# Moving the value products of a pair of attention units from the even slot to the odd slot of a TensorE schedule

## The chip, the cores and the metric

The kernel runs on one core of one Trainium2 chip. The metric is the device time of one execution in microseconds (us). A few figures below come from one profiled execution of the program; the other times are of executions without the profiler.

## The reference, cut to what matters

One layer of a mixer: a combined input projection feeds a gated short convolution and a stick-breaking attention, for a prompt of 1024 tokens and for 8 sequences of one new token each with 4096 cached tokens. The part that the change touches is the attention of the prompt:

```python
def _stick_breaking(q, k, v, b_sb, q_pos, k_pos):
    z = jnp.einsum('bqhd,bkhd->bhqk', q, k).astype(jnp.float32) * (HEAD_DIM ** -0.5)
    z = z + b_sb.astype(jnp.float32)[None, :, None, None]
    mask = k_pos[None, :] < q_pos[:, None]
    log_keep = jnp.where(mask, jax.nn.log_sigmoid(-z), 0.0)
    after = lax.cumsum(log_keep, axis=3, reverse=True) - log_keep
    a = jnp.where(mask, jnp.exp(jax.nn.log_sigmoid(z) + after), 0.0)
    return jnp.einsum('bhqk,bkhd->bqhd', a.astype(v.dtype), v)
```

There are 8 heads of 64 channels. All matrices are float32.

## The kernel before, in words

**Groups.** The 8 heads are worked on two at a time, in four passes that the code calls groups: one written out for g = 0, then a loop over g = 1 to 3. Each engine (TensorE, VectorE, ScalarE, GpSimd and SyncE for DMA) has its own program, and they meet at semaphores. Within a group every program is cut into slots, `t` = 0 to 31 (to 33 on TensorE). Nothing but the order in which the code is written sets the order of an engine's work.

**Units.** Slots 0 to 7 project queries, keys and values. From slot 8 on the attention runs over 24 units, `u = t - 8`. A unit is one head, one tile of 128 queries and a block of 1 to 4 key tiles; units 2n and 2n+1 are the two heads of the same tiles and are called a pair here. `UNITS` lists them. For each unit, in this order:

- `scores(u)` on TensorE, for both units of a pair in the even slot: products of `kT` and `qT`, each with 64 rows of the array (for blocks on the diagonal, a full-array product of `ident_b` and `unseen` stands ahead). They go to one of three PSUM banks.
- `clamp` on VectorE, three activations on ScalarE (`rise`, `sp`, `ps<-sp`), a scan and a subtraction on VectorE (`zc<-zc,ps`, line 1030).
- `turn(u)` on TensorE, in the next slot: transposes of `zc` by `ident`, full array (line 1300). It waits for the subtraction.
- `weights(u)` on ScalarE: the exponential into `av`. `scores` of the next pair waits for it, since its bank is used again.
- `outputs(u)` on TensorE, for both units of a pair: the value products of `av` and `vN`, 64 columns of the array for each head, the two heads side by side.

**What else TensorE does in these slots.** `project` computes the remaining parts of the input projection, one chunk of 344 columns in every two slots (`hT` and `wsl`, full array, 8 matmuls): one matmul on either side of the even slot's `turn`, four ahead of the odd slot's `turn` and two behind it. `page_values(t)` multiplies cached value pages by the decode weights (`ring` and `apad`, four matmuls on 32 columns of the array each); in the attention slots it stands in even ones but for slot 33. `own_heads_T` (`ones` and `om`) stands at the end of slot 18 in groups 1 to 3, and `cumulate` (`spd` with `ntri` and `nones`) at the end of slot 12.

**Line 1144** is the one line on which nearly all matmuls are recorded, so they are told apart by their operands. The trace holds two records for each matmul of `hT,wsl`, `kT,qT`, `av,vN`, `ring,apad` and `ones,om`, and one for each transpose; the listing of the program's order counts each once.

Of the kernel before, what the change touches and what calls it, by code (L numbers as in the profile page):

```python
# [106 lines left out]
def stick_breaking_mixer(nc, x_prompt, x_sample, c_prompt, c_sample, cache_k, cache_v, state_conv,  # L107
# [4 lines left out]
    with ctx:  # L112
# [1029 lines left out]
        def _(pe):  # L1142
            def mm(out, l, r, start, stop):
                return nc.tensor.matmul(out, l, r, start=start, stop=stop, skip_group_check=True)  # L1144
# [75 lines left out]
            def body(g, first, last_):  # L1220
                def project(m, part, chunk, ks=range(KT)):

                    if first and part == Q_:
                        pe.wait_ge(h_ready, 1 + KT * (chunk + 1))
                    if ks[0] == 0:
                        if chunk == 0:
                            pe.wait_ge(w_full[part % 2], 16 * (4 * g + part // 2 + 1))
                        if not (first and m < 2):
                            pe.wait_ge(pj_free, PJ * g + m - 1)
                    for k in ks:  # L1230
                        last = mm(ps[:, PJB + m % 2, 0:CH], wsl[:, part % 2, k, :], hT[:, k, CH * chunk:CH * (chunk + 1)],
                                  k == 0, k == KT - 1)
                    if ks[-1] == KT - 1:
                        last.then_inc(pj_full, 1)
# [26 lines left out]
                def cumulate(k):  # L1261

                    misc_ready(M_CUM1 if k else M_CUM0)
                    pe.wait_ge(d_sp, 2 * g + k + 1)
                    mm(ps[:, MB, 0:256], ntri[:, :].bitcast(F32), spd[:, :], True, True)
                    mm(ps[:, MB, 256:512], nones[:, :].bitcast(F32), spd[:, :], True, True).then_inc(ms_full, 1)

                def page_values(t):
                    parity, quad = quad_of(t)
                    if quad is None or (first and parity == 1):  # L1270
                        return
                    value_quad(2 * g - parity, quad)

                def own_heads_T(parity):
                    pe.wait_ge(d_om, 2 * g - parity + 1)
                    heads_T(2 * g - parity)

                def scores(u):

                    t, b0, nb, _ = UNITS[u]  # L1280
                    if u == 0:
                        pe.wait_ge(pj_free, PJ * g + 6)
                    if not (first and u < 2):
                        pe.wait_ge(a_ready, NU * g + u - 1)
                    diagonal = b0 + nb - 1 == t
                    if diagonal:
                        for h in range(2):
                            mm(ps[:, Z + (u + h) % 3, P * (nb - 1):P * nb], unseen[:, :], ident_b[:, :], True, False)
                    for h in range(2):
                        rows_ = slice(HD * h, HD * (h + 1))  # L1290
                        z = mm(ps[:, Z + (u + h) % 3, 0:P * nb], qT[rows_, P * t:P * (t + 1)],
                               kT[rows_, P * b0:P * (b0 + nb)], not diagonal, True)
                        z.then_inc(z_full, 1)

                def turn(u):

                    lo, nb = first_col(u), UNITS[u][2]
                    pe.wait_ge(lw_ready, NU * g + u + 1)
                    for j in range(nb):
                        last = nc.tensor.transpose(ps[:, Z + u % 3, P * j:P * (j + 1)],  # L1300
                                                   zc[:, u % 3, lo + P * j:lo + P * (j + 1)], ident[:, :])
                    last.then_inc(lwT_full, 1)

                def outputs(u):

                    t, b0, nb, _ = UNITS[u]
                    pe.wait_ge(a_ready, NU * g + u + 2)
                    if u == 0:
                        pe.wait_ge(pj_free, PJ * g + 8)
                        if not first:  # L1310
                            pe.wait_ge(ob_ready, g)
                    if u == 8:
                        pe.wait_ge(o_free, g + 1)
                    cols = slice(P * (t % 4), P * (t % 4 + 1))
                    for j in range(nb):
                        for h in range(2):
                            o = mm(ps[HD * h:HD * (h + 1), OB, cols], vN[:, b0 + j, HD * h:HD * (h + 1)],
                                   av[:, (u + h) % 4, P * j:P * (j + 1)],
                                   j == 0 and (t < 4 or b0 > 0), j == nb - 1 and b0 == 0)
                            if j == nb - 1:  # L1320
                                o.then_inc(pv_done, 1)

                def key_rows(n):
                    misc_ready(M_KN0 + n)
                    if n < 2:
                        for j in range(4):
                            last = nc.tensor.transpose(ps[:, MB, P * j:P * (j + 1)],  # L1327
                                                       kT[:, P * (4 * n + j):P * (4 * n + j + 1)], ident[:, :])
                    else:
                        last = nc.tensor.transpose(ps[0:NB, MB, 0:P], kT[:, SEQ:NT], ident[:, :])  # L1330
                    last.then_inc(ms_full, 1)
# [18 lines left out]
                for t in range(8, SLOTS + 2):  # L1350
                    u = t - 8
                    if u < NU and u % 2 == 0:
                        scores(u)
                    if u % 2 == 0 and u >= 4:
                        outputs(u - 4)
                    page_values(t)
                    if u < NU:
                        m, ks = 9 + u // 2, KS[u % 2]
                    else:
                        m, ks = 21 + u - NU, (range(0, 4), range(4, KT))  # L1360
                    project(m, GC_ + (m - 9) // 3, (m - 9) % 3, ks[0])
                    if 1 <= u <= NU:
                        turn(u - 1)
                    project(m, GC_ + (m - 9) // 3, (m - 9) % 3, ks[1])
                    if t == 12:
                        cumulate(0)
                    if t == 8:
                        key_rows(2)
                    if t == 18 and not first:
                        own_heads_T(1)  # L1370
# [22 lines left out]
            def heads_T(seq):  # L1393
                for c in range(GROUPS):
                    last = mm(ps[:, DB, c:c + 1], om[:, P * c:P * (c + 1)], ones[:, 0:1], True, True)
                last.then_inc(d_oT, 1)

            run_groups(pe, body)

            def conv_rows():  # L1400
# [105 lines left out]
```

## Time and profile before

| | us |
|---|---|
| median of 3 runs | 873.62 |
| lowest, highest | 872.91, 875.14 |
| the profiled execution, its own time | 872.5 |
| its span, first to last instruction | 870.7 |
| TensorE busy in the span | 825.4 |
| VectorE busy | 526.9 |
| GpSimd busy | 376.9 |
| ScalarE busy | 348.9 |

The busy times are sums over the span. The attention slots of the four groups lie at about 111 to 226, 275 to 393, 443 to 561 and 611 to 729 us. The last 140 us are the output projection.

In a list in order of time, consecutive records of the same kind on an engine are merged into one row. The end of a matmul is modelled and overlaps the next one's start, so that what a run of matmuls costs is read from its start to the start of the next row, and not from its own duration.

### The profile page before, as it was taken

Reading aid. Unit: us, or ns where it says so; the run is one execution under the profiler, and the core shown is the slowest. Engines: PE = TensorE matmul, PEld = TensorE weight load, DVE = VectorE, ACT = ScalarE, POOL = GpSimd, SP = SyncE. Lnnn points to the kernel's source line nnn. Section 1 sums busy time; section 2 is a strip of 40 time slices with the busy share of each in tenths; the row PEclk is TensorE's granted clock in tenths of the full one; section 3 lists DMA queues with packets and bytes.
Section 4 is the critical chain, followed back from the end, with each engine's and each line's share of the span. In section 5 each row is a group of like instructions: output and inputs, shape, how many; then the busy total and the mean of one; then the engine's idle time right before and its main releaser. Section 6 shows DMA issues by size and latency. Waiting matters only on the chain.

```text
span 870.7 us, 15500 instructions
## 1 busy us (share of the span) xinstructions
PE 825.4 (95%) x4267; PEld 488.4 (56%) x4267; DVE 526.9 (61%) x691; ACT 348.9 (40%) x682; POOL 376.9 (43%) x186
## 2 busy tenths in 40 slices
PE   0899989999999999999999999999999999899996
PEld 0455756555667565565765655658555555344442
DVE  2554678676584767737857768287686774223334
ACT  6311057574112575811136666211565741111222
POOL 0006782653677355525865455268446430100000
PEclk9989999999999999999999999999999999999998
DMA  8997685576788866657888675687986757373101
GB/s 320 331 309 254 219 268 168 170 226 207 234 253 270 276 208 215 222 172 252 270 271 261 223 244 177 200 256 252 282 249 212 238 185 302 106 236 100 71 24 51
DMA packets 129221, 191.25 MB, mean 220 GB/s; under 512 B 9817, under 2 KB 50822, under 8 KB 129121
## 3 DMA queue, kind: packets, MB, share of 16 engines
q1 hardware_dynamic: 97920, 174.38, 60.9%
q10 hardware_dynamic: 31200, 15.73, 6.4%
q8 instruction: 39, 0.64, 0.3%
q14 instruction: 62, 0.50, 0.2%
HBM read 181.58 MB, written 8.51 MB: 218 GB/s over the span
## 4 chain that ended last, share of the span: by engine, by line
PE 88%; DVE 3%; issue 2%; SPq 2%; DMA 2%; ACT 1%; POOL 1%; POOLq 0%; DVEq 0%; ACTq 0%
PE ps L1144 83%; PE ps L1300 4%; DMA pages<-in_page_table_dram 1%; PE ps L1185 1%; SPq L319 1%; POOL prod L539 1%; DMA hT<-in_w_out_dram 1%; DVE xy L851 1%; DVE ps L1024 0%; DMA ring<-in_cache_v_dram 0%; PE ps L1327 0%; SPq L359 0%; SPq L351 0%; DVE zc L1030 0%; ACT gcb L572 0%
## 5 line engine op out<-in xcount | busy, mean ns | idle before, releaser
L1144 PE MATMUL ps<-hT,wsl 128*128 128x344 f32 x1344 | 425.3, 458 | 3.5 <-issue 3.5
L539 POOL TENSOR_TENSOR prod<-ring,qb 128x1024 f32<-128x1024 f32 x128 | 313.2, 2470 | 220.3 <-DMA ring<-in_cache_k_dram 93.9
L1144 PEld LDWEIGHTS ps<-hT,wsl 128*128 128x128 f32 x1344 | 241.6, 190 | 156.7 <-issue 43.0
L1000 DVE TENSOR_REDUCE zd<-prod 128x16 f32<-128x1024 f32 x128 | 154.1, 1213 | 37.1 <-POOL prod L539 35.9
L1010 DVE TENSOR_SCALAR zc<-ps,bsb 128x512 f32<-128x512 f32 (+3 forms) x96 | 55.5, 613 | 70.3 <-PE ps L1144 68.9
L1144 PE MATMUL ps<-ring,apad 128*8 128x512 f32 (+1 forms) x608 | 82.9, 626 | 2.5 <-DMA ring<-in_cache_v_dram 2.2
L572 ACT ACTIVATE av<-ps 128x512 f32<-128x512 f32 (+3 forms) x96 | 46.7, 487 | 86.2 <-PE ps L1300 85.4
L1144 PE MATMUL ps<-hT,xy 128*128 128x512 f32 x160 | 72.1, 594 | 0.5 <-DMA hT<-in_w_out_dram 0.5
L1024 DVE TENSOR_TENSOR_SCAN ps<-rise,ps 128x512 f32<-128x512 f32 (+3 forms) x64 | 65.6, 1025 | 9.8 <-ACT ps L572 8.7
L1144 PEld LDWEIGHTS ps<-wsl,hT 128*128 128x128 f32 (+1 forms) x576 | 63.5, 181 | 6.2 <-ACT vN L572 2.6
L1144 PE MATMUL ps<-wsl,hT 128*128 128x128 f32 (+1 forms) x576 | 66.5, 275 | 0.0
L572 ACT ACTIVATE rise<-ps,bsh 128x512 f32<-128x512 f32 (+3 forms) x96 | 55.2, 575 | 26.7 <-DVE zc L1010 26.4
L1030 DVE TENSOR_TENSOR zc<-zc,ps 128x512 f32<-128x512 f32 (+3 forms) x96 | 52.8, 550 | 2.2
L1144 PEld LDWEIGHTS ps<-hT,xy 128*128 128x128 f32 x160 | 30.1, 190 | 40.7 <-issue 38.7
L1300 PEld LDWEIGHTS ps<-ident,zc 128*128 128x128 f32 x288 | 36.8, 141 | 25.5 <-DVE zc L1030 5.5
L1300 PE MATMUL ps<-ident,zc 128*128 128x128 f32 x288 | 47.3, 273 | 2.7 <-DVE zc L1030 2.7
L572 ACT ACTIVATE sp<-zc 128x512 f32<-128x512 f32 (+3 forms) x96 | 49.7, 518 | 0.0
L572 ACT ACTIVATE ps<-sp 128x512 f32<-128x512 f32 (+3 forms) x96 | 47.5, 495 | 3.0
L1144 PEld LDWEIGHTS ps<-av,vN 128*64 128x64 f32 x576 | 30.5, 136 | 28.2 <-issue 24.2
L565 POOL TENSOR_TENSOR rs<-ss,half 128x1 f32<-128x1 f32 x8 | 4.3, 543 | 91.9 <-DVE ss L1128 91.9
L1144 PE MATMUL ps<-kT,qT 64*128 64x512 f32 (+3 forms) x192 | 44.0, 535 | 0.0
L1144 PE MATMUL ps<-av,vN 128*64 128x128 f32 x576 | 42.0, 281 | 0.0
(210 smaller groups left out, 662.6 us busy)
## 6 DMA issues: line engine op xcount, KB each, us to landing
ring<-in_cache_k_dram SPq DMA_DIRECT2D x256, 256.0 KB, 3.0
ring<-in_cache_v_dram SPq DMA_DIRECT2D x256, 256.0 KB, 3.0
wsl<-in_w_in_dram ACTq DMA_DIRECT2D x30, 512.0 KB, 5.7
ring<-in_w_ada_dram SPq DMA_DIRECT2D x6, 2048.0 KB, 11.3
xy<-in_x_prompt_dram SPq DMA_DIRECT2D x2, 2048.0 KB, 10.4
out_dram<-oT SPq DMA_DIRECT2D x8, 512.0 KB, 4.0
ring<-in_x_prompt_dram SPq DMA_DIRECT2D x8, 512.0 KB, 6.5
hT<-in_w_out_dram SPq DMA_DIRECT2D x5, 512.0 KB, 5.6
```

What stands on the lines that cost most here:

```text
L319: sp_e.dma_start(xs, x_sample.rearrange("b l d -> (b l) d")).then_inc(small_in, 16)
L539: pool.tensor_tensor(prod[:, p % 2].rearrange("p (j c) -> p j c", j=2), kring[:, p % 4], qb[:, p // 16].unsqueeze(1).to_broadcast([P, 2, H ...
L565: pool.tensor_tensor(rs[:, 20 + t % 2:21 + t % 2], ss[:, 20 + t % 2:21 + t % 2], half[:, 0:1], ALU.pow).then_inc(m_rstd, 1)
L572: nc.scalar.activation(out, in_, func, **kw).then_inc(done, 1)
L851: v.tensor_scalar(xy[:, t, :], xy[:, t, :], rs[:, t:t + 1], None, ALU.mult).then_inc(x_scaled, 1)
L1000: v.tensor_reduce(zd[:, t // 16, :, r:r + 2], prod[:, t % 2].rearrange("p (j h d) -> p h j d", j=2, h=NH), AX_X, ALU.add)\
L1010: v.tensor_scalar(zc[:, u % 3, lo:QC], ps[:, Z + u % 3, 0:QC - lo], bsb[:, bass.ds(2 * g + h, 1)], CLAMP, ALU.add, ALU.min).then_inc(zc_re ...
L1024: v.tensor_tensor_scan(back(sums), back(rise[:, par_, lo + 1:QC + 1]), back(sums), start, ALU.add, ALU.add).then_inc(scan_done, 1)
L1030: v.tensor_tensor(zc[:, u % 3, lo:QC], zc[:, u % 3, lo:QC], sums, ALU.subtract)\
L1144: return nc.tensor.matmul(out, l, r, start=start, stop=stop, skip_group_check=True)
L1185: last = nc.tensor.transpose(ps[:, n % 4, P * j:P * (j + 1)], xy[:, 4 * (n % 2) + j, P * (n // 2):P * (n // 2 + 1)], ident[:, :])
L1300: last = nc.tensor.transpose(ps[:, Z + u % 3, P * j:P * (j + 1)], zc[:, u % 3, lo + P * j:lo + P * (j + 1)], ident[:, :])
```

## The change

Two lines of TensorE's program. The value products of the pair (u-4, u-3) stood in even slots, behind `scores(u)` and ahead of the page products. The products of the same pair now stand in the slot after, which is odd, at its head, ahead of the four projection matmuls. The last pair's products, behind the loop, stay.

```diff
                     u = t - 8
                     if u < NU and u % 2 == 0:
                         scores(u)
-                    if u % 2 == 0 and u >= 4:
-                        outputs(u - 4)
+                    if u % 2 == 1 and u >= 5:
+                        outputs(u - 5)
                     page_values(t)
                     if u < NU:
                         m, ks = 9 + u // 2, KS[u % 2]
```

No other engine's program changes. Three places on TensorE follow. The first is slots 20 and 21 of the first group, where the products of units 8 and 9 move, before (`kT,qT` are the scores, `av,vN` the products, `ring,apad` the pages, `ident,zc` the transposes):

```order
78 L1144 MATMUL ps<-kT,qT 128x512 x2
79 L1144 MATMUL ps<-av,vN 64x128 x8
80 L1144 MATMUL ps<-ring,apad 8x512 x4
81 L1144 MATMUL ps<-hT,wsl 128x344
82 L1300 MATMUL ps<-ident,zc 128x128
83 L1144 MATMUL ps<-hT,wsl 128x344 x5
84 L1300 MATMUL ps<-ident,zc 128x128 x4
85 L1144 MATMUL ps<-hT,wsl 128x344 x2
```

and the same slots in the changed program:

```order
81 L1144 MATMUL ps<-kT,qT 128x512 x2
82 L1144 MATMUL ps<-ring,apad 8x512 x4
83 L1144 MATMUL ps<-hT,wsl 128x344
84 L1300 MATMUL ps<-ident,zc 128x128
85 L1144 MATMUL ps<-hT,wsl 128x344
86 L1144 MATMUL ps<-av,vN 64x128 x8
87 L1144 MATMUL ps<-hT,wsl 128x344 x4
88 L1300 MATMUL ps<-ident,zc 128x128 x4
89 L1144 MATMUL ps<-hT,wsl 128x344 x2
```

The eight products (64x128) have left the place between two other narrowed shapes and stand between full-array projection matmuls, of which five stood in one run before.

The second place is the end of slot 18 and the head of slot 19 in the loop over groups 1 to 3, in the changed program, where `own_heads_T` (`ones,om`) precedes the moved products:

```order
270 L1300 MATMUL ps<-ident,zc 128x128 x4
271 L1144 MATMUL ps<-hT,wsl 128x344
272 L1275 REGISTER_ALU
273 L1144 MATMUL ps<-ones,om 128x1 x4
274 L1307 ISA
275 L1144 MATMUL ps<-av,vN 64x128 x8
276 L1144 MATMUL ps<-hT,wsl 128x344 x4
```

Before, the four `hT,wsl` matmuls followed `ones,om` directly. The third place is the end of a group, slots 32 and 33 of the first group, before:

```order
127 L1144 MATMUL ps<-hT,wsl 128x344 x2
128 L1144 MATMUL ps<-av,vN 64x128 x8
129 L1144 MATMUL ps<-ring,apad 8x512 x4
130 L1144 MATMUL ps<-hT,wsl 128x344 x4
131 L1300 MATMUL ps<-ident,zc 128x128 x4
132 L1144 MATMUL ps<-hT,wsl 128x344 x4
133 L1144 MATMUL ps<-ring,apad 8x512 x4
```

and after:

```order
136 L1144 MATMUL ps<-hT,wsl 128x344 x2
137 L1144 MATMUL ps<-ring,apad 8x512 x4
138 L1144 MATMUL ps<-hT,wsl 128x344 x4
139 L1300 MATMUL ps<-ident,zc 128x128 x4
140 L1144 MATMUL ps<-hT,wsl 128x344 x4
141 L1144 MATMUL ps<-av,vN 64x128 x8
142 L1144 MATMUL ps<-ring,apad 8x512 x4
```

Here the odd slot has page products of its own, and the moved products stand in front of those, as they did in slot 32.

## Rows read from the trace of the kernel before

**Rows 1.** The page: engine busy times, and the chain that ended last by engine.

```profile
PE 825.4 (95%) x4267; PEld 488.4 (56%) x4267; DVE 526.9 (61%) x691; ACT 348.9 (40%) x682; POOL 376.9 (43%) x186
...
PE 88%; DVE 3%; issue 2%; SPq 2%; DMA 2%; ACT 1%; POOL 1%; POOLq 0%; DVEq 0%; ACTq 0%
```

**Rows 2.** Waits of PE: who waited for whom, us in total, times, longest.

```profile
PE ps L1300 <- DVE zc L1030: 2.7, 4, 2.1
```

**Rows 3.** Busy time by stretch; the stretch of group 1.

```profile
core 0: us, PE busy (x) PEld busy (x) DVE busy (x) ACT busy (x) POOL busy (x), PEclk, DMA share, GB/s
275.00:443.00 168.00, 165.92 (x919) 103.78 (x919) 115.36 (x138) 74.68 (x147) 91.82 (x40) 1.00 0.75 233
```

**Rows 4.** Timeline of PE, group 2, slots 18 and 19: start, duration, what.

```profile
482.54 0.49 PE L1144 MATMUL ps<-kT,qT 64*128 64x128 f32 x4
482.97 1.09 PE L1144 MATMUL ps<-av,vN 128*64 128x128 f32 x16
483.99 0.85 PE L1144 MATMUL ps<-hT,wsl 128*128 128x344 f32 x2
484.67 0.60 PE L1300 MATMUL ps<-ident,zc 128*128 128x128 f32 x4
485.11 0.74 PE L1144 MATMUL ps<-hT,wsl 128*128 128x344 f32 x2
485.69 0.95 PE L1144 MATMUL ps<-ones,om 128*128 128x1 f32 x8
486.50 2.56 PE L1144 MATMUL ps<-hT,wsl 128*128 128x344 f32 x8
488.90 0.27 PE L1300 MATMUL ps<-ident,zc 128*128 128x128 f32 x1
```

**Rows 5.** Timeline of PE, group 2, slot 33 and behind the loop.

```profile
547.58 1.05 PE L1144 MATMUL ps<-ring,apad 128*8 128x512 f32 x8
548.56 4.89 PE L1144 MATMUL ps<-hT,wsl 128*128 128x344 f32 x16
553.39 1.09 PE L1144 MATMUL ps<-av,vN 128*64 128x128 f32 x16
554.41 4.89 PE L1144 MATMUL ps<-hT,wsl 128*128 128x344 f32 x16
559.14 0.95 PE L1144 MATMUL ps<-ones,om 128*128 128x1 f32 x8
```

**Rows 6.** Timeline of PE: slot 10, first group and group 2, then slot 22, group 2.

```profile
119.47 0.70 PE L1144 MATMUL ps<-kT,qT 64*128 64x256 f32 x4
120.11 0.85 PE L1144 MATMUL ps<-hT,wsl 128*128 128x344 f32 x2
120.79 0.27 PE L1300 MATMUL ps<-ident,zc 128*128 128x128 f32 x1
...
450.84 1.06 PE L1144 MATMUL ps<-ring,apad 128*8 128x512 f32 x8
451.83 0.84 PE L1144 MATMUL ps<-hT,wsl 128*128 128x344 f32 x2
...
499.44 0.44 PE L1144 MATMUL ps<-av,vN 128*64 128x128 f32 x4
499.81 1.06 PE L1144 MATMUL ps<-ring,apad 128*8 128x512 f32 x8
```

**Rows 7.** Timeline of PE, first group: transposes of units 6 and 8 that waited.

```profile
139.21 0.66 PE L1300 MATMUL ps<-ident,zc 128*128 128x128 f32 x4 [0.18 <-DVE zc L1030]
...
147.38 0.66 PE L1300 MATMUL ps<-ident,zc 128*128 128x128 f32 x4 [0.28 <-DVE zc L1030]
```

**Rows 8.** Timeline of DVE, first group: the subtraction of unit 7.

```profile
141.45 0.69 DVE L1030 TENSOR_TENSOR zc<-zc,ps 128x512 f32<-128x512 f32 x1
```

**Rows 9.** Timeline of PE, first group: the transposes of unit 7.

```profile
143.61 0.60 PE L1300 MATMUL ps<-ident,zc 128*128 128x128 f32 x4
```

## The prediction

> **What bounds the kernel now.** I read the page first: TensorE (PE) is busy 825.4 of 870.7 us, and 88% of the chain that ended last is PE's [rows 1]. The next engine, VectorE, is busy for 526.9. An average can hide stages, so the stretch of a whole group comes next: PE is busy for 165.92 of 168.00 us in group 1, at a granted clock of 1.00, the upper of its two levels [rows 3]. Then the list of PE's waits, for what could be won: in the slots that the change touches PE waited only for VectorE's subtraction ahead of a transpose, four times, 2.7 us together, one of them 2.1 us long [rows 2]. That long one and one other stand in slots 9 and 11 of the first group, ahead of the first product that moves. The other two, ahead of the transposes of units 6 and 8 of the first group, show 0.18 and 0.28 us [rows 7]. Everything else in these slots is matmuls issued one behind the other. So the time of these stages is the sum of what TensorE issues, and the question is whether the same matmuls in another order take the same time. For that I read the timeline of PE from the start of a row to the start of the next.
>
> **What a neighbour costs.** A run of matmuls on the full array next to matmuls on a part of it pays at the seam, and the rows allow this to be split.
>
> - Leaving the products: two records of projection behind products take 483.99 to 484.67, 0.68 us; two records behind a transpose, which is full-array too, take 485.11 to 485.69, 0.58 us [rows 4]. Entering the full array again costs 0.10.
> - Entering the products: 16 projection records that follow pages and precede products take 548.56 to 553.39, 4.83 us; 16 that follow products and precede a full-array shape take 554.41 to 559.14, 4.73 [rows 5]. Both have paid the 0.10 of the first kind at their start, so that the seam ahead of the products is another 0.10.
> - The products themselves: sixteen records take 1.02 behind scores (482.97 to 483.99) [rows 4] and 1.02 behind a projection (553.39 to 554.41) [rows 5]. Their own length, with what they pay at their start and end, does not depend on what stands ahead.
> - What they leave behind in the even slot: two projection records directly behind scores take 120.11 to 120.79, 0.68, as behind products [rows 4, 6]. Pages directly behind scores take 450.84 to 451.83, 0.99, and behind a projection 547.58 to 548.56, 0.98 [rows 5, 6]. The even slot therefore gets shorter by the products' run and by nothing more: its other seams are still there, since scores and pages use a part of the array too.
>
> So a moved pair takes its run along and adds one trip from the full array to half of its columns and back, 0.10 + 0.10 = 0.20 us, on the engine that sets the end. Here the even slot had that trip anyway, and the odd slot had none.
>
> This is the place to weigh the Trainium skill. TensorEngine Tiling (Array Packing), section Tiling Modes, says that a change of the tiling mode, and not just of the tile, drains TensorE. By that rule too each pair adds a switch in and a switch out; the rows above give its price here. Against it stands, in the Trainium skill too, TensorE: Matmul & The Clock Gate, section Step-by-step: what each phase is for, by which weight loads are pulled ahead of running matmuls into the background buffer; by that the seam behind the products would be free. The 0.68 against 0.58 says that here it is not.
>
> **The sum.** Eleven pairs move in each group, the ones of units 0 to 21; the twelfth stays.
>
> 1. Pairs that go between two full-array runs. In the first group 10, all but the last of the eleven. In groups 1 to 3 nine each. 10 + 27 = 37 pairs at 0.20 = **+7.4 us**. One of them in each group follows the cumulation of slot 12, which is full-array as well, so I count it like the others.
> 2. The pair of units 20 and 21 goes from slot 32 to slot 33, where page products stand behind it and no projection between. Slot 32 keeps its trip for the pages, slot 33 had one for its own. Four times **0**.
> 3. The pair of units 6 and 7 in groups 1 to 3 goes behind the products with `ones,om`, a form with one column. The projection behind those already pays: eight records take 486.50 to 488.90, 2.40 us [rows 4], where half of the 4.73 less its 0.10 gives 2.31 [rows 5]. So the way back adds only 0.01 to 0.02. Whether the way in, from this form to the products, costs 0.10 or nothing, no row shows. Between 0.01 and 0.20 I take 0.10, the middle, as the run before is full-array but short: 3 x 0.10 = **+0.3 us** (0.0 to 0.6).
> 4. What waits absorb. The two waiting transposes of the first group stand in slots 15 and 17, behind the moved products of units 2, 3 and 4, 5. Their subtractions are reached from the scores two rows above, over clamp, activations and scan. Between those scores and the transpose PE now issues the same matmuls and one trip more, so each wait shrinks by what the trip costs: 0.18 and 0.20 of 0.20 [rows 7], **-0.4 us**. The first two waits stay.
>
> Sum: 7.4 + 0 + 0.3 - 0.4 = **+7.3 us**.
>
> **Waits that the move could add, taken at nothing.** The transposes of odd units stand in even slots, so they now come earlier after the one before, by the run of products that left, up to 1.02 us. The least margin is that of unit 7 in the first group: its subtraction ends at 141.45 + 0.69 = 142.14 and its transpose starts at 143.61, 1.47 later [rows 8, 9]. Less 1.02 that leaves 0.45, and the products now in the odd slot ahead add 0.20 again. The transposes of even units keep the same work ahead of them, as in step 4. Scores wait for the exponential of the unit two before; that is released by the transpose of the odd slot, and the two projection matmuls between them stay. The exponential also waits until the products four units back have freed its buffer; those are now issued in the same slot but ahead of the transpose for which it waits anyway, so it never waits longer for them. ScalarE's copy of the first 512 outputs is in the same case: it comes behind the exponential of unit 10, whose transpose stands behind the moved products of units 6 and 7. The products of unit 8 wait for that copy and are a slot later, which helps. Page products come at most 1.02 earlier in a slot; SyncE's loads for them wait for pages used two rounds before and gain as much at the other end. No queue is passed: the step issues no DMA, and the other programs are the same.
>
> **The rivals.**
>
> A. *Only the way in is paid.* If the weights of the projection behind the moved products are loaded while the products run, a pair costs only the 0.10 of the way in: 37 x 0.10 + 0.2 - 0.3 = +3.6 us, 877.2. Against it speaks that the projection behind products has its extra 0.10 in the rows [rows 4]. Chance 0.06. The rule on weight loads from TensorE: Matmul & The Clock Gate of the Trainium skill would give this case.
>
> B. *A new wait in the even slots.* If ScalarE or VectorE reaches the subtractions of odd units later than now, by more than the margin of 0.45 us, PE waits where it doesn't wait now. With half a microsecond at three transposes in each of four groups that is 3 x 4 x 0.5 = 6 us on top, +13 us or 886.9. Nothing moves on those engines, and what releases them is not later. Chance 0.04.
>
> C. *Faster.* Sixteen product records take 1.02 us and four take 499.44 to 499.81, 0.37 [rows 6], so a record costs 0.65 / 12 = 0.054 and a run a fixed 0.15. If that fixed part is the price of standing between two other partial shapes and goes away between projections, and the 0.20 doesn't come, 44 x 0.15 = 6.6 us are won and with the 0.4 of the waits 7.0: 866.6. It decides from the point where a run between projections is shorter than 1.02; the products behind the loop stand just so and take 1.02, and the projection ahead of them is lengthened [rows 5]. Chance 0.03.
>
> D. *No change.* The move makes even and odd slots more alike in length, and shorter gaps on PE give back what the trips cost. PE's idle time in a group sums to 168.00 - 165.92 = 2.1 us [rows 3], and only what of it lies in the attention slots could be won; the waits found there are those of step 4. Between -2.6 and +2.6 us I give it 0.05.
>
> That the change doesn't do what it says is excluded by the program's order: the eleven pairs stand in odd slots.
>
> **How the numbers follow.** The forecast, seams at full price, has 0.82. Against the profiled execution it gives 872.5 + 7.3 = 879.8. The median of the runs, 873.6, is 1.1 us above that execution, and the forecast is for a median: 873.6 + 7.3 = **880.9 us**. For the range: with the seams each read 0.01 short or long a trip is 0.18 to 0.22, which moves the sum by 0.7; step 3 adds 0.3, and the runs before lie from 872.9 to 875.1. Upwards that makes 880.9 + 0.7 + 0.3 + 1.5 = 883.4. Downwards it reaches to rival A at 877.2. The range **877.2 to 883.4** leaves out B, C and D, 0.12 together. A change of under 0.3% (2.6 us) can't be told from none here. Faster 0.03 (C); same 0.05 (D); slower 0.92 (forecast, A and B).
>
> **What would show it.** In the timeline after, a run of projection, then products, then a run of eight projection records (four matmuls) ahead of the odd slot's transposes: the eight should take 2.41 to 2.42 us to the transposes, as eight do behind `ones,om` or products, and not 2.31, and the row ahead of the products should be 0.10 longer than its records cost elsewhere. Slots 8 to 33 should take 1.9 us longer in groups 1 to 3 and 1.6 in the first. Scores, pages and products should keep their lengths. PE's waits for the subtraction should fall from 2.7 to about 2.3. The prediction is wrong if a wait for `zc` or `av` on PE grows in even slots, if the even slot shrinks by more than the products' run, or if the projection behind the products isn't lengthened.

## The result and the profile after

| | before | after |
|---|---|---|
| median | 873.31 us (4 runs) | 881.01 us (4 runs) |
| lowest to highest | 872.91 to 875.14 | 880.39 to 883.47 |
| ratio to before, 95% interval | | 1.0089 [1.0065, 1.0114] |
| span of the profiled execution | 870.7 | 878.6 |

The change makes the kernel slower by 0.9%, 7.7 us (the interval is 5.7 to 10.0). Timed again beside other kernels the ratio was 1.0083 [1.0058, 1.0107].

**The seams.** A seam is a place where the shape of the array changes between two runs of matmuls. The first place to look at is slots 18 and 19 of group 2, which answer to [rows 4]. Timeline of PE, changed kernel: start, duration, engine, line, what, count.

```profile
488.80 0.74 PE L1144 MATMUL ps<-hT,wsl 128*128 128x344 f32 x2
489.38 0.95 PE L1144 MATMUL ps<-ones,om 128*128 128x1 f32 x8
490.26 1.09 PE L1144 MATMUL ps<-av,vN 128*64 128x128 f32 x16
491.29 2.58 PE L1144 MATMUL ps<-hT,wsl 128*128 128x344 f32 x8
493.70 0.27 PE L1300 MATMUL ps<-ident,zc 128*128 128x128 f32 x1
...
495.18 1.13 PE L1144 MATMUL ps<-kT,qT 64*128 64x512 f32 x4
496.88 1.06 PE L1144 MATMUL ps<-ring,apad 128*8 128x512 f32 x8 [0.57 <-ACT apad L572]
```

The products take 490.26 to 491.29, 1.03 us, where they took 1.02. The one-column products ahead of them take 0.88 instead of 0.81, and the eight projection records behind them 2.41 (491.29 to 493.70), where they took 2.40. Together that is +0.09 for this pair, the special one of a group, since it stands behind `ones,om`. The last row shows something new, the page products of slot 20 waiting for ScalarE's exponential into `apad`. They start 1.70 us after the scores.

An ordinary pair, in slot 17 of group 2, the same view:

```profile
481.68 0.74 PE L1144 MATMUL ps<-hT,wsl 128*128 128x344 f32 x2
482.35 0.88 PE L1144 MATMUL ps<-av,vN 128*64 128x128 f32 x12
483.15 2.58 PE L1144 MATMUL ps<-hT,wsl 128*128 128x344 f32 x8
485.57 0.60 PE L1300 MATMUL ps<-ident,zc 128*128 128x128 f32 x4
```

The two projection records ahead of the products take 0.67 and not 0.58, the way in. The eight behind them take 2.42 and not 2.31, the way back. Where the transposes had waited before, the picture differs. Slots 15 to 17 of the first group:

```profile
135.55 0.74 PE L1144 MATMUL ps<-hT,wsl 128*128 128x344 f32 x2
136.23 0.66 PE L1144 MATMUL ps<-av,vN 128*64 128x128 f32 x8
136.81 2.58 PE L1144 MATMUL ps<-hT,wsl 128*128 128x344 f32 x8
139.38 0.66 PE L1300 MATMUL ps<-ident,zc 128*128 128x128 f32 x4
...
142.98 0.60 PE L1300 MATMUL ps<-ident,zc 128*128 128x128 f32 x4
143.41 0.74 PE L1144 MATMUL ps<-hT,wsl 128*128 128x344 f32 x2
144.09 0.88 PE L1144 MATMUL ps<-av,vN 128*64 128x128 f32 x12
144.89 2.58 PE L1144 MATMUL ps<-hT,wsl 128*128 128x344 f32 x8
147.56 0.66 PE L1300 MATMUL ps<-ident,zc 128*128 128x128 f32 x4
```

The way in is 0.68 again (135.55 to 136.23, 143.41 to 144.09). The eight records behind the products take 2.57 and 2.67 (136.81 to 139.38, 144.89 to 147.56) instead of 2.42, since these two transposes still wait for their subtraction, by 0.15 and 0.25 us. Both records carry no bracket any more: what is left of the wait no longer shows as idle time of PE, whose modelled ends cover it.

**One group, added up.** Busy time by stretch, group 1 from its first scores to the cumulation at its end, in the kernel before and then in the changed one (columns: stretch, its length, then busy time and count of PE, weight loads, DVE, ACT, POOL, granted clock, DMA share, GB/s):

```profile
275.24:391.56 116.32, 116.32 (x646) 68.14 (x644) 79.16 (x108) 65.76 (x133) 53.82 (x26) 1.00 0.71 223
```

```profile
276.94:395.78 118.84, 118.27 (x645) 67.49 (x644) 79.52 (x108) 65.29 (x133) 54.27 (x26) 1.00 0.70 221
```

The stretch is 2.52 us longer. Nine ordinary pairs at 0.20, the special one at 0.09 and 0.64 of waiting for `apad` make 2.53. In the kernel before PE was busy for all of the stretch, at the upper level of the clock in both.

The list of PE's waits after:

```profile
PE ps L1300 <- DVE zc L1030: 2.6, 3, 1.8
PE ps L1144 <- ACT apad L572: 1.6, 3, 0.6
```

The first row answers to [rows 2]. The second had no counterpart. It lists the idle time alone; from the start of the scores to the start of the pages, the excess over the 1.06 that scores without a wait take is 0.17, 0.64, 0.64 and 0.49 us in the four groups, 1.9 in all.

**The whole.** Read in the same way, the attention slots of the four groups are longer by 1.5, 2.5, 3.4 and 2.4 us, 9.7 together, and the rest of the program is shorter by 1.8, which gives the 7.9 of the spans. The 1.8 lies where nothing moved, for the most part between the attention slots of groups 1 and 2 (1.0) and behind those of the last group (1.2). In 9.7 there are 7.3 for 37 trips (0.198 each), 0.3 for the three special pairs and 1.9 for `apad`; 0.4 of the two waits of [rows 7] is given back, and 0.3 of the 2 us wait in slot 9, which varies from profile to profile. The remaining 0.8 is a wait in slot 11 of group 2, ahead of anything that moved (timeline of PE, then of POOL, changed kernel):

```profile
459.59 0.44 PE L1300 MATMUL ps<-ident,zc 128*128 128x128 f32 x2 [0.64 <-DVE zc L1030]
```

```profile
454.85 2.37 POOL L539 TENSOR_TENSOR prod<-ring,qb 128x1024 f32<-128x1024 f32 x1 [1.98 <-DMA ring<-in_cache_k_dram]
```

GpSimd's product waited for a page of keys from memory, VectorE's reduction of it stands ahead of the scan on its queue, and the subtraction was late. It is not of this change: by the starts of rows it occurs with 0.2 to 1.5 us in slot 11 of one or two groups in every profile of the other kernels, for example in the kernel of the run e7 below, in which nothing ahead of slot 32 is touched. The one profile of the kernel before doesn't have it, so how often it comes there is open. Run e7, timeline of POOL, then of PE:

```profile
450.29 2.39 POOL L539 TENSOR_TENSOR prod<-ring,qb 128x1024 f32<-128x1024 f32 x1 [2.07 <-DMA ring<-in_cache_k_dram]
...
455.04 0.44 PE L1300 MATMUL ps<-ident,zc 128*128 128x128 f32 x2 [0.79 <-DVE zc L1030]
```

### The profile page after: what moved, and what is told of

It reads as the page before. It is cut to its first block, busy times and chain, and to the rows that moved or that the text cites. A ratio compares the mean times of both kernels' runs of the same rounds, so it can differ in the third digit from the quotient of the medians.

```text
span 878.6 us, 15500 instructions
## 1 busy us (share of the span) xinstructions
PE 831.8 (95%) x4267; PEld 484.9 (55%) x4267; DVE 516.9 (59%) x691; ACT 347.4 (40%) x682; POOL 374.4 (43%) x186
## 4 chain that ended last, share of the span: by engine, by line
PE 86%; DMA 4%; issue 3%; SPq 2%; DVE 2%; ACT 2%; POOL 1%; ACTq 0%; POOLq 0%; DVEq 0%
PE ps L1144 82%; PE ps L1300 4%; DMA ring<-in_w_ada_dram 3%; SPq L319 1%; POOL prod L539 1%; DMA hT<-in_w_out_dram 1%; DVE ps L1024 0%; PE ps L1327 0%; DMA ring<-in_cache_v_dram 0%; SPq L359 0%; SPq L351 0%; ACT rise L572 0%; ACT gcb L572 0%; DVE zc L1030 0%; ACTq L621 0%
## 5 line engine op out<-in xcount | busy, mean ns | idle before, releaser
L1144 PE MATMUL ps<-hT,wsl 128*128 128x344 f32 x1344 | 434.3, 461 | 2.7 <-issue 2.7
L1144 PEld LDWEIGHTS ps<-hT,wsl 128*128 128x128 f32 x1344 | 238.4, 190 | 156.9 <-issue 49.6
```

## The experiments

**The new wait.** In the kernel before, the products of units 8 and 9 stood between the scores of slot 20 and its pages, and the exponential into `apad` (ScalarE, ACT) was done by then. Group 2, timeline of PE, then of ACT:

```profile
490.37 1.13 PE L1144 MATMUL ps<-kT,qT 64*128 64x512 f32 x4
491.43 1.09 PE L1144 MATMUL ps<-av,vN 128*64 128x128 f32 x16
492.45 1.05 PE L1144 MATMUL ps<-ring,apad 128*8 128x512 f32 x8
```

```profile
491.29 0.41 ACT L572 ACTIVATE apad<-zb 128x256 f32<-128x256 f32 x1
```

In the changed kernel the same exponential runs from 496.10 to 496.51 (timeline of ACT), while the scores are through at 496.24:

```profile
496.10 0.41 ACT L572 ACTIVATE apad<-zb 128x256 f32<-128x256 f32 x1
```

Two kernels take the wait away from the changed one. The first leaves one pair in its place:

```diff
-                    if u % 2 == 1 and u >= 5:
+                    if u % 2 == 1 and u >= 5 and u != 13:
                         outputs(u - 5)
+                    if u == 12:
+                        outputs(8)
                     page_values(t)
```

> The changed kernel, but the products of units 8 and 9 stay in the even slot 20. Theory: the change costs two things, a trip from the full array to half its columns and back for each moved run (0.20 us each, 37 of them), and a new wait of the page products of slot 20 for the exponential into apad, which in the changed kernel stand directly behind the scores (0.17 us in the first group, 0.64 in each other, 2.1 together). Then this run is 4 x 0.20 + 2.1 = 2.9 us below the changed kernel, 878.1, and PE's wait for apad is gone. Rival, trips alone and the wait made up elsewhere: 0.8 below, 880.2.

Measured: 1.0059 [1.0037, 1.0080], which is +5.2 us over the kernel before (3.2 to 7.0). Theory asked for +4.8 and the rival for +6.9, and the interval holds both. PE's list of waits has no `apad` any more.

The second computes the exponential a slot earlier, on ScalarE:

```diff
-                    if t == 19:
+                    if t == 18:
                         decode_a(g, 0, first)
```

> The changed kernel, but ScalarE computes the exponential into apad a slot earlier (slot 18 instead of 19). Theory: the wait of the page products of slot 20 goes away and nothing else moves, 2.1 us below the changed kernel, 878.9; PE's wait for apad is gone. Rival, the wait costs nothing because something later is waited for anyway: 881.0.

Measured: 1.0088 [1.0063, 1.0113]. PE's waits no longer list `apad`, and in the first group the pages follow the scores by 1.06 us (timeline of PE):

```profile
158.23 1.13 PE L1144 MATMUL ps<-kT,qT 64*128 64x512 f32 x4
159.29 1.05 PE L1144 MATMUL ps<-ring,apad 128*8 128x512 f32 x8
```

The time of the whole program had not moved against the changed kernel: +7.7 us over the kernel before (5.5 to 9.9), where theory asked for +5.6. That was a miss, though its interval reaches down to the theory. So the three were timed again on one chip:

> The changed kernel once more, beside the two that follow, since the first comparison could not tell apart 0 and 2 us between it and the run with the early exponential. Theory: 37 trips at 0.20, 0.27 for the pair behind the one-column products, 1.9 of waits for apad, 0.4 of old waits given back: +9.1 us over the kernel before. Rival, the wait for apad doesn't reach the end: +7.2.

> The changed kernel with the exponential into apad a slot earlier, timed again. Theory: +7.2 us over the kernel before, 1.9 below the changed kernel timed beside it. Rival: no difference to the changed kernel.

> The changed kernel with the products of units 8 and 9 left in slot 20, timed again. Theory: four trips and the wait for apad less, 2.7 us below the changed kernel timed beside it, +6.4 over the kernel before. Rival, trips alone: 0.8 below it.

Measured: changed kernel 1.0083 [1.0058, 1.0107], early exponential 1.0072 [1.0050, 1.0095], pair left in place 1.0070 [1.0044, 1.0095]. The order is the expected one, but the intervals overlap, and neither a difference of 1.9 us nor none is shown by these times. The profiles decide more sharply. The stretch of group 1 is 118.84 and 118.82 us in the two profiles of the changed kernel, 118.19 in both of the early exponential, shorter by the wait of 0.64, and 117.99 in both with the pair left in place, shorter by one trip more. Summed over the four groups, without the wait of slot 11, the attention slots of the two profiles of the changed kernel take 471.9 and 472.3 us, those of the early exponential 470.4 and 470.5. The wait is gone there, and 1.7 us of stage time with it. What the rest of the program takes varies by more than that: over the profiles of this study, from 404.5 us to 409.5.

**The wait alone.** The kernel before, with pages ahead of the products in even slots:

```diff
-                    if u % 2 == 0 and u >= 4:
-                        outputs(u - 4)
                     page_values(t)
+                    if u % 2 == 0 and u >= 4:
+                        outputs(u - 4)
```

> The kernel before, but in even slots the page products stand ahead of the value products instead of behind them. The number of changes between shapes of the array stays. Theory: no trip is added, so only the new wait of slot 20's pages for apad shows, 2.1 us at most: 875.4 against 873.3. Rival, that the price of the change comes from pages directly behind scores in every even slot: 881. Rival, that the wait costs nothing: 873.3.

Measured: 1.0018 [1.0002, 1.0034], which is +1.6 us (0.2 to 3.0). The pages of slot 20 wait as in the changed kernel, here in group 2 (timeline of PE):

```profile
490.49 1.13 PE L1144 MATMUL ps<-kT,qT 64*128 64x512 f32 x4
492.19 1.06 PE L1144 MATMUL ps<-ring,apad 128*8 128x512 f32 x8 [0.57 <-ACT apad L572]
```

Pages directly behind scores in every even slot are not what makes the change slow, as that would have been +7. Whether all of the new wait reaches the end of the program, the times don't show: here the interval just leaves out zero, and the early exponential above did not bring its 1.9 back clearly. This profile also has waits for late keys in two groups (1.5 us in slot 11 of group 3, 0.9 in slot 17 of group 1), which have nothing to do with the edit.

**Trips by number.** Five of the eleven pairs moved, then only the last:

```diff
-                    if u % 2 == 0 and u >= 4:
+                    if u % 2 == 0 and u >= 4 and not 14 <= u <= 22:
                         outputs(u - 4)
+                    if u % 2 == 1 and 15 <= u <= 23:
+                        outputs(u - 5)
```

> The kernel before, with only the products of the five pairs 10 to 18 of each group moved to the odd slot. Theory: 20 trips at 0.20 = +4.0 us and no wait for apad, since pair 8 stays: 877.3 against 873.3. Rival, the cost is made mostly by waits at the pairs with the least margin and not by each move alike: 875 or less.

Measured: 1.0047 [1.0028, 1.0066], +4.1 us (2.4 to 5.8) for the 4.0 of 20 trips. The stretch of group 1 is 117.30 us, 0.98 longer for its five trips.

```diff
-                    if u % 2 == 0 and u >= 4:
+                    if u % 2 == 0 and 4 <= u < 24:
                         outputs(u - 4)
+                    if u == 25:
+                        outputs(20)
                     page_values(t)
```

> The kernel before, with only the products of units 20 and 21 moved from slot 32 to slot 33, where page products stand behind them. Theory: both slots keep their trips, so nothing changes, 873.3. Rival, each move costs its 0.20 wherever it goes: 874.1.

Measured: 0.9998 [0.9980, 1.0015]. The move that adds no trip costs nothing that can be seen, though 0.8 us could not have been seen either. The trace tells them apart. Slots 32 and 33 and the end of the first group (timeline of PE):

```profile
208.52 1.05 PE L1144 MATMUL ps<-ring,apad 128*8 128x512 f32 x8
209.50 2.58 PE L1144 MATMUL ps<-hT,wsl 128*128 128x344 f32 x8
211.92 0.60 PE L1300 MATMUL ps<-ident,zc 128*128 128x128 f32 x4
212.35 2.48 PE L1144 MATMUL ps<-hT,wsl 128*128 128x344 f32 x8
214.76 1.09 PE L1144 MATMUL ps<-av,vN 128*64 128x128 f32 x16
215.79 1.06 PE L1144 MATMUL ps<-ring,apad 128*8 128x512 f32 x8
216.78 4.89 PE L1144 MATMUL ps<-hT,wsl 128*128 128x344 f32 x16
```

Eight projection records take 2.42 behind the pages in slot 32 and 2.41 ahead of the products in slot 33. In the kernel before they took the same, behind the pages of slot 32 and ahead of those of slot 33. The stretches of groups 1 and 2 are the same as before within 0.02 us.

**The price of one more run.** The changed kernel with each pair's products cut in two:

```diff
                     if u % 2 == 1 and u >= 5:
-                        outputs(u - 5)
+                        outputs(u - 5, 0)
                     page_values(t)
...
-                    project(m, GC_ + (m - 9) // 3, (m - 9) % 3, ks[0])
+                    if u % 2 == 1 and u >= 5:
+                        project(m, GC_ + (m - 9) // 3, (m - 9) % 3, ks[0][:2])
+                        outputs(u - 5, 1)
+                        project(m, GC_ + (m - 9) // 3, (m - 9) % 3, ks[0][2:])
+                    else:
+                        project(m, GC_ + (m - 9) // 3, (m - 9) % 3, ks[0])
```

(and `outputs` gets the second argument, by which it issues the first or the second half of a pair's key tiles).

> The changed kernel, but the products of a pair are cut into two runs, with two of the odd slot's projection matmuls between them (pairs of one key tile stay whole, so 36 pairs are cut). Nothing else is added. Theory: a further run between projections costs its fixed part of 0.15 and a trip of 0.20, 36 x 0.35 = 12.6 us, 893.6. Rival, only the trip is paid for a run and the fixed part belongs to the products as a whole: 36 x 0.20 = 7.2, 888.2. Rival, the price of the change isn't a price of seams: 881.

Measured: 1.0229 [1.0204, 1.0254], +20.0 us over before (17.8 to 22.2). Theory gave 20.3 (893.6 against 873.3), the two rivals 15 and 8, and both are outside. Slot 19 of group 2 (timeline of PE):

```profile
499.30 0.66 PE L1144 MATMUL ps<-av,vN 128*64 128x128 f32 x8
499.89 1.42 PE L1144 MATMUL ps<-hT,wsl 128*128 128x344 f32 x4
501.24 0.66 PE L1144 MATMUL ps<-av,vN 128*64 128x128 f32 x8
501.83 1.42 PE L1144 MATMUL ps<-hT,wsl 128*128 128x344 f32 x4
503.09 0.27 PE L1300 MATMUL ps<-ident,zc 128*128 128x128 f32 x1
```

Products now take 0.59 + 0.59 = 1.18 instead of 1.03, the projection 1.35 + 1.26 = 2.61 instead of 2.41. That is the fixed 0.15 and the trip of 0.20, for the same matmuls. The stretch of group 1 is 121.95 us, 3.11 longer than in the changed kernel, where nine cut pairs at 0.35 make 3.15.

**Fewer runs.** If each run costs, the kernel before can be made faster by having fewer. First the last pair goes next to the pages of slot 33:

```diff
+                    if u == 25:
+                        outputs(NU - 2)
                     page_values(t)
...
-                outputs(NU - 2)
                 project(23, BC_, 2)
```

> The kernel before, but the last pair's products (units 22 and 23), which stand alone between projection matmuls behind the loop, are put in front of the page products of slot 33. Theory: one trip less in each group, 4 x 0.20 = 0.8 us won, 872.5 against 873.3, if the exponential of unit 23 is in time. Rival: the wait for it takes the gain back, 873.3 or more.

Measured: 0.9992 [0.9974, 1.0010], the expected size and no result by time alone. In the profile PE waits for nothing there, and the stretch of group 1 takes 116.12 us instead of the 116.32 above, the 0.20 of one trip.

Then runs are merged as well, where the transposes have room:

```diff
-        av = sb("av", [P, 4, QC])
+        av = sb("av", [P, 6, QC])
...
-                    if u % 2 == 0 and u >= 4:
+                    if u in (6, 16):
+                        outputs(u - 6)
+                    if u % 2 == 0 and 6 <= u < 24 and u != 14:
                         outputs(u - 4)
+                    if u == 25:
+                        outputs(20)
+                        outputs(22)
                     page_values(t)
...
-                outputs(NU - 2)
```

(and the six buffers in place of four where `av` is indexed and freed).

> The kernel before, with fewer runs of products: as the run before (units 22 and 23 with the pages of slot 33), and units 20 and 21 there too, the products of units 0 and 1 together with those of 2 and 3 in slot 14, those of 10 and 11 with 12 and 13 in slot 24; the exponentials get six buffers for four. Theory: three runs less at a fixed part of 0.15 and one trip less at 0.20 in each group, 4 x 0.65 = 2.6 us won, 870.7 against 873.3. Rival: the transposes of units 4 and 14, which lose the products ahead of them, start to wait and take half of it back, 872.

Measured: 0.9963 [0.9947, 0.9979], -3.2 us, the only kernel of the study that is faster than before beyond its interval. Slot 33 of the first group (timeline of PE):

```profile
215.25 1.97 PE L1144 MATMUL ps<-av,vN 128*64 128x128 f32 x32
217.15 1.06 PE L1144 MATMUL ps<-ring,apad 128*8 128x512 f32 x8
```

Two pairs in one run take 1.90 and not twice 1.02. Its stretch of group 1 is 115.65 us against 116.32, 0.67 for the 0.65 of theory. The rival didn't come: the rows ahead of the transposes of units 4 and 14 are as long as before in all four groups (2.31 to 2.32 and 2.89 to 2.90 us).

The other groups of this one profile don't show the gain. Its attention slots take 466.9 us together against 463.0. Late keys cost 1.4, 1.0 and 0.6 us there, in slot 11 of groups 2 and 3 and in slot 17 of group 3. In the first group PE was idle for 2.9 us ahead of the first transposes of slot 9, where it was 2.1 in the kernel before, and behind that the granted clock stood at the lower of its two levels for some 5 us (busy time by stretch, this run, then the kernel before):

```profile
120.00:124.00 4.00, 4.00 (x11) 2.01 (x11) 2.08 (x6) 2.16 (x7) 2.25 (x1) 0.50 1.09 377
```

```profile
120.00:124.00 4.00, 3.96 (x15) 2.26 (x13) 3.37 (x6) 3.88 (x12) 3.43 (x3) 1.00 1.08 389
```

By the rest of the stage that cost 2.6 us, an estimate. The profiles of the five pairs moved and of the cut runs show the same behind idle times of 2.3 and 2.4 us, at about 1.4 each. In the others that idle time was 1.8 to 2.2 and the clock stayed at 1.00. So single trips are best compared by the stretch of group 1, which is free of both in every profile but that of the kernel with pages first.

## Why the prediction was right, and where it was not

The forecast was 880.9 us, the median is 881.0, and the range holds it. The agreement is closer than the working deserves. The forecast was +7.3 on a median of 873.6, and four executions of the kernel before put that at 873.3, so that the change is +7.7. One step missed besides. In the profiled execution the 1.9 us that it left out are covered by luck, by a rest of the program that was 1.8 us shorter.

- *What bounds the kernel*: right. But for the waits named below, PE's time in the attention slots is the sum of what it issues, and the same matmuls took longer.
- *The price of a neighbour*: right, 0.20 a trip. The projection ahead of products takes 0.68 instead of 0.58, that behind them 2.41 or 2.42 instead of 2.31. Five pairs cost 4.1 us, and cutting the runs cost 20.0 in all against 20.3. TensorEngine Tiling (Array Packing) in the Trainium skill, section Tiling Modes, says that a change of tiling mode drains TensorE. The trace agrees in that each of the two changes costs time, 0.10 us; what PE does in that time it doesn't show.
- *Ordinary pairs, +7.4*: 7.3. *Last pair, 0*: it is 0 in the trace. *Special pair, 0.10 each*: 0.09, where I had only a middle between two bounds.
- *Old waits, -0.4*: 0.19 and 0.20, by starts of rows in both traces. PE's listed waits for the subtraction fell only from 2.7 to 2.6 and not to 2.3, as the one of slot 11 in group 2 is new.
- *Waits that the move could add, taken at nothing*: wrong in one place. For the page products, which come up to 1.02 us earlier in their slot, I asked only whether the pages are there. They have a second operand, `apad`, which ScalarE computes in slot 19, as its last step there. In the kernel before, the products of units 8 and 9 stood between the scores and these pages and covered that; behind the scores alone the pages are too early. In group 2 of the kernel before the exponential ended at 491.70 and the pages started at 492.45, 0.75 later. In the changed kernel, where they wait for it, they start 0.37 behind its end (496.51 to 496.88), so only 0.38 of the 0.75 was margin, and the 1.02 that moved away less 0.38 is the 0.64 measured. The wait costs 1.9 us a program in the stage, and +1.6 (0.2 to 3.0) on the whole by the kernel with pages first.
- With it the sum would have been +9.1, which both intervals of the changed kernel hold (up to +10.0 and +9.4), as they hold +7.3. By the profiles it is the better account of the attention slots, and the difference to the spans lies in the rest of the program, which was 1.8 us shorter in the one profile and varies by 5 from one to the next. Why the rest varies was not tried. There is one lead: of the 29 executions of the kernel before beside the run e4, the nine with a mean granted clock of 0.990 or more have a median of 873.4 us, the ten with 0.987 or less one of 875.3.

The rivals: *only the way in is paid* falls by the 2.42 behind products; *a new wait in the even slots* was right in that a wait came, but it is at the pages and not at the odd units' transposes, which didn't wait, and it is small; *faster* and *no change* fall by the time. A part of *faster* came back in another form: the fixed 0.15 of a run can be saved, but by merging runs and not by moving them.

## What to carry to other kernels

On a TensorE that hardly waits, count the places where the shape of the array changes, not only the matmuls: here each trip from the full array to half its columns and back cost 0.20 us, and each run of products 0.15 besides, so a narrow run belongs next to another narrow run. When work is taken out from in front of a step, ask for every operand of that step what made it, and when; the load that one thinks of first may not be the late one. A margin is worth checking for each group of a loop, since the same wait was 0.17 in one and 0.64 in another.

## What the runs showed that I had not expected

A short wait of PE need not show as idle time: before, transposes 0.34 and 0.44 us late by the starts of rows showed 0.18 and 0.28; after, they still came 0.15 and 0.25 us late with no bracket on their rows, and the wait for `apad` in the first group, 0.17, is in no list of waits. And a late page of keys reaches TensorE over GpSimd and VectorE's queue, by 0.2 to 1.5 us in slot 11 of one group or another and at times in slot 17, in kernels that differ nowhere near.
